# Two attentions of a transformer block: gate pieces later, output-projection pieces earlier, and a later wait for the values

**Profiler page.** One profiled execution on the slowest core, in us unless ns is written; L12 is line 12 of the kernel. 1 busy time (PEld: TensorE's weight loads), 2 busy tenths in 40 slices (PEclk: granted clock), 3 DMA queues, 4 the chain that ended last, 5 costly groups with the idle time before them and its releaser, 6 DMA issues. The chain is left out here.

```text
span 1516.1 us, 19776 instructions
## 1 busy us (share of the span) xinstructions
PE 1430.8 (94%) x6818; PEld 1140.0 (75%) x6818; DVE 977.8 (64%) x1523; ACT 737.8 (49%) x1265; POOL 259.2 (17%) x237
## 2 busy tenths in 40 slices
PE   6999899979989999999998999998999999999996
PEld 4777777767767888887886787777777878888774
DVE  6578786558697655654214758985474568888444
ACT  5335555543545544443114437775454346666332
POOL 3025533230350000000002000111120012222111
PEclk9999999989999999999999999999999999999998
DMA  9363333336512332322221332212223310000321
GB/s 384 97 247 99 95 125 125 97 99 221 189 61 84 100 93 93 101 83 84 97 97 57 118 97 64 63 50 98 75 92 98 97 56 15 29 29 29 125 70 69
DMA packets 39882, 151.67 MB, mean 100 GB/s; under 512 B 4784, under 2 KB 4928, under 8 KB 39040
## 3 DMA queue, kind: packets, MB, share of 16 engines
q1 hardware_dynamic: 29664, 105.92, 21.6%
q0 software_dynamic: 10144, 44.76, 8.2%
HBM read 144.37 MB, written 6.29 MB: 99 GB/s over the span
## 5 line engine op out<-in xcount | busy, mean ns | idle before, releaser
L668 PE MATMUL ps<-a_hi,w_hi 128*128 128x512 f32 x880 | 363.1, 413 | 16.3 <-issue 9.3
L669 PE MATMUL ps<-a_lo,w_hi 128*128 128x512 f32 x880 | 351.7, 400 | 0.0
L670 PE MATMUL ps<-a_hi,w_lo 128*128 128x512 f32 x880 | 351.5, 399 | 0.0
L1640 DVE TENSOR_TENSOR w_lo<-w_raw,w_hi 128x1024 fp32r<-128x1024 f32 x126 | 165.3, 1312 | 106.4 <-ACT w_hi L1154 105.9
L668 PEld LDWEIGHTS ps<-a_hi,w_hi 128*128 128x128 f32 x880 | 168.2, 191 | 59.8 <-issue 14.8
L670 PEld LDWEIGHTS ps<-a_hi,w_lo 128*128 128x128 f32 x880 | 167.8, 191 | 41.0
L669 PEld LDWEIGHTS ps<-a_lo,w_hi 128*128 128x128 f32 x880 | 168.3, 191 | 35.7 <-issue 0.5
L1154 ACT ACTIVATE w_hi<-w_raw 128x1024 fp32r<-128x1024 f32 x138 | 144.7, 1049 | 78.4 <-PE ps L670 56.3
L573 POOL TENSOR_TENSOR sq<-sq 128x512 f32<-128x512 f32 x36 | 49.6, 1377 | 533.4 <-ACT sq L1169 533.4
L668 PE MATMUL ps<-b_hi,w_hi 128*128 128x512 f32 x240 | 97.8, 407 | 0.4 <-DVE b_lo L2106 0.4
L670 PE MATMUL ps<-b_hi,w_lo 128*128 128x512 f32 x240 | 94.8, 395 | 0.0
(11 more groups left out here) (340 smaller groups left out, 2991.2 us busy)
## 6 DMA issues: line engine op xcount, KB each, us to landing
w_raw<-in_w SPq DMA_DIRECT2D x198, 512.0 KB, 3.5
ada_a<-in_ada POOLq DMA_DIRECT2D x16, 512.0 KB, 7.9
ada_g<-in_ada POOLq DMA_DIRECT2D x16, 512.0 KB, 3.8
ada_b<-in_ada POOLq DMA_DIRECT2D x16, 512.0 KB, 4.2
x_resid<-in_x POOLq DMA_DIRECT2D x2, 2048.0 KB, 10.4
pl_store<-pl_out POOLq DMA_DIRECT2D x2, 2048.0 KB, 11.5
pl<-pl_store POOLq DMA_DIRECT2D x2, 2048.0 KB, 9.3
alibi<-in_alibi POOLq DMA_DIRECT2D x16, 192.0 KB, 2.7
```

Source lines behind the costliest of these rows:

```text
L668: pe.matmul(o, w[0], r[0], start=start, stop=False, skip_group_check=skip)
L669: pe.matmul(o, w[0], r[1], start=False, stop=False, skip_group_check=skip)
L670: return pe.matmul(o, w[1], r[0], start=False, stop=stop, skip_group_check=skip)
L1640: dve.tensor_tensor(w_lo[:, n % SLOTS, :], raw, hi, ALU.subtract).then_inc(w_lo_done, 1)
```

**Timings so far.**

- time, median of 3: 1518.9 us (1517.69 to 1520.18)
- the profiled execution: 1517.88 us, span 1516.1 us
- granted TensorE clock, mean: 0.978 of full speed
- TensorE matmul busy: 1430.8 us (94%)
- VectorE busy: 977.8 us (64%)
- ScalarE busy: 737.8 us (49%)
- GpSimd busy: 259.2 us (17%)

**Task.**

```python
def token_mixer(h, w_in, b_in, rel_bias, w_attn_o, w_dw, b_dw, g_ln, b_ln,
                w_conv_o, b_conv_o, w_mix_o):
    z = h @ w_in + b_in
    splits = list(np.cumsum(IN_WIDTHS)[:-1])
    q, k, v, glu_a, glu_b, gate_a, gate_b = jnp.split(z, splits, axis=-1)
    a = chunked_rel_attention(q, k, v, rel_bias) @ w_attn_o
    u = glu_a * jax.nn.sigmoid(glu_b)
    u = causal_dwconv(u, w_dw, b_dw)
    u = jax.nn.silu(layer_norm(u, g_ln, b_ln))
    cb = u @ w_conv_o + b_conv_o
    y = jax.nn.sigmoid(gate_a) * a + jax.nn.sigmoid(gate_b) * cb
    return y @ w_mix_o
...
def windowed_gqa(u, w_in, sink, w_out):
    B_, S, _ = u.shape
    nb = S // BLOCK
    proj = u @ w_in
    q, k, v, z = jnp.split(proj, [A_WIDTH, A_WIDTH + A_KV_WIDTH, A_WIDTH + 2 * A_KV_WIDTH], axis=-1)
    q = q.reshape(B_, nb, BLOCK, A_KV_HEADS, A_GROUP, A_HEAD_DIM).swapaxes(0, 1)
    k = k.reshape(B_, S, A_KV_HEADS, A_HEAD_DIM)
    v = v.reshape(B_, S, A_KV_HEADS, A_HEAD_DIM)
    pad = ((0, 0), (BLOCK, BLOCK), (0, 0), (0, 0))
    kp = jnp.pad(k, pad)
    vp = jnp.pad(v, pad)
    scale = A_HEAD_DIM ** -0.5
    slopes = alibi_slopes(A_HEADS).reshape(A_KV_HEADS, A_GROUP)
    sink_l = sink.astype(jnp.float32).reshape(A_KV_HEADS, A_GROUP)
    qi = jnp.arange(BLOCK)
    kj = jnp.arange(3 * BLOCK)
    rel = (kj[None, :] - BLOCK) - qi[:, None]
    dist = jnp.abs(rel).astype(jnp.float32)
    in_window = jnp.abs(rel) <= WINDOW

    def block_fn(args):
        q_blk, b = args
        start = b * BLOCK
        k_blk = lax.dynamic_slice_in_dim(kp, start, 3 * BLOCK, axis=1)
        v_blk = lax.dynamic_slice_in_dim(vp, start, 3 * BLOCK, axis=1)
        s_pos = start - BLOCK + kj
        valid = in_window & ((s_pos >= 0) & (s_pos < S))[None, :]
        logits = jnp.einsum('bqkgd,bskd->bkgqs', q_blk, k_blk).astype(jnp.float32) * scale
        logits = logits - slopes[:, :, None, None] * dist
        logits = jnp.where(valid, logits, NEG_BIG)
        sink_col = jnp.broadcast_to(sink_l[None, :, :, None, None], logits.shape[:-1] + (1,))
        probs = jax.nn.softmax(jnp.concatenate([logits, sink_col], axis=-1), axis=-1)[..., :-1]
        return jnp.einsum('bkgqs,bskd->bqkgd', probs.astype(v_blk.dtype), v_blk)

    o = lax.map(block_fn, (q, jnp.arange(nb)))
    o = o.swapaxes(0, 1).reshape(B_, S, A_WIDTH)
    return (o * jax.nn.silu(z)) @ w_out
```

**Modification.** The `z` pieces move four steps later: the first four pieces of the first tile stay ahead of the banded loop, and steps 0 to 59 take the other 60. Steps 62 to 67 take six pieces of the first output tile. Behind the loop come six pieces of the second output tile, then the last two pieces of the first and of the second, then the other six tiles. ScalarE's and VectorE's gate work moves with the `z` tiles. In the first attention the wait for all value tiles goes from ahead of the loop to the third step of the values' product. One small product for the modulation vector (`mod_group(2)`) goes ahead of a wait.

```diff
--- before.py
+++ after.py
@@ -153,10 +153,14 @@
     return order
 
 
+Z_AHEAD = KT // 2
+OUT_FIRST, OUT_BLOCKS = KT * KT - Z_AHEAD + 2, 6
+
+
 def gate_piece(i):
 
 
-    return divmod(i, KT) if 0 <= i < KT * (KT - 1) else None
+    return divmod(i + Z_AHEAD, KT) if 0 <= i < KT * KT - Z_AHEAD else None
 
 
 def banded_tiles():
@@ -167,7 +171,7 @@
         if t == 0 and 2 <= h <= A_HEADS + 1:
             order.append(("o", h - 2))
         if gate_piece(i) is not None and gate_piece(i)[1] == KT - 1:
-            order.append(("z", gate_piece(i)[0] + 1))
+            order.append(("z", gate_piece(i)[0]))
     return order
 
 
@@ -381,8 +385,7 @@
         LT["a_q"] = plan(KT, tmp_w, tmps_a)
         LT["a_k"] = plan(2, R["k_a"])
         LT["a_v"] = plan(NT, R["v_a"])
-        LT["a_z"] = plan(1, R["z_t"])
-        tile2, z_at = {}, {0: LT["a_z"]}
+        tile2, z_at = {}, {}
         for kind, j in banded_tiles():
             tile2[kind, j] = len(evicted)
             if kind == "z":
@@ -787,6 +790,8 @@
                 pe.wait_ge(pt_ready, a.n0 + i + 1)
                 (h, t), j = a.step(i), i % 2
                 tile = a.lin(h // 2 * 2 + t // 2)
+                if a is attn1 and i == 2:
+                    pe.wait_ge(R["v"], NT)
                 if j == 0:
                     free_bank(tile)
                 o = ps[:, tile % LIN, 2 * P * j:2 * P * j + 2 * P]
@@ -888,7 +893,6 @@
             token_tiles(LT["v"], CH["v"], 4, A, D_ATTN, KT)
 
             pe.wait_ge(R["qk"], 8)
-            pe.wait_ge(R["v"], NT)
             pe.wait_ge(conv_step, FIRST_TAPS)
 
             def gate_blocks(blocks):
@@ -932,8 +936,8 @@
             pair_attention(attn1, mixer_rest, first_gates)
 
             pe.wait_ge(pt_ready, n1)
+            mod_group(2, acc_g)
             pe.wait_ge(R["o1"], H1 // 2)
-            mod_group(2, acc_g)
             for f in range(KT):
                 w = weights(CH["ac"] + f)
                 for j, src in enumerate(((qk_hi, qk_lo), (cv_hi, cv_lo))):
@@ -1031,48 +1035,53 @@
                 m = pe.transpose(ps[:, STAT_BANK, P * t:P * t + P], rs[:, 5 % 3, P * t:P * t + P], ident[:, :])
             m.then_inc(R["rcol_t"], 1)
             token_tiles(LT["a_v"], CH["a_v"], 2, A, 256, KT)
-            tiles("a_z", 1, A)
+
+            def z_block(f, k):
+
+                if k == 0:
+                    free_bank(z_at[f])
+                m = mm3(ps[:, z_at[f] % LIN, :], cols(weights(CH["a_z"] + f), P * k), (a_hi[:, k, :], a_lo[:, k, :]), k == 0, k == KT - 1, skip=True)
+                if k == KT - 1:
+                    m.then_inc(lin_done, 1)
+
+            for k in range(Z_AHEAD):
+                z_block(0, k)
             pe.wait_ge(R["q_a"], KT)
             pe.wait_ge(R["k_a"], 2)
             pe.wait_ge(R["v_a"], NT)
 
-            def gate_block(i):
-
-                piece = gate_piece(i)
-                if piece is None:
-                    return
-                f, k = piece[0] + 1, piece[1]
+            def out_block(l, src, o_ready, k, f=0):
+
+                pe.wait_ge(o_ready, k + 1)
                 if k == 0:
-                    free_bank(z_at[f])
-                    weights(CH["a_z"] + f)
-                slot = (CH["a_z"] + f) % SLOTS
-                m = mm3(ps[:, z_at[f] % LIN, :], cols((w_hi[:, slot, :], w_lo[:, slot, :]), P * k),
-                        (a_hi[:, k, :], a_lo[:, k, :]), k == 0, k == KT - 1)
+                    free_bank(LT[l + "_out"] + f)
+                w = weights(CH[l + "_out"] + f)
+                m = mm3(ps[:, (LT[l + "_out"] + f) % LIN, :], cols(w, P * k), (src[0][:, k, :], src[1][:, k, :]), k == 0, k == KT - 1, skip=True)
                 if k == KT - 1:
                     m.then_inc(lin_done, 1)
 
+            def gate_block(i):
+
+                if gate_piece(i) is not None:
+                    z_block(*gate_piece(i))
+                elif 0 <= i - OUT_FIRST < OUT_BLOCKS:
+                    out_block("a", B, R["o2"], i - OUT_FIRST)
+
             pair_attention(attn2, gate_block)
 
-            def out_block(l, src, o_ready, k):
-
-                pe.wait_ge(o_ready, k + 1)
-                if k == 0:
-                    free_bank(LT[l + "_out"])
-                w = weights(CH[l + "_out"])
-                m = mm3(ps[:, LT[l + "_out"] % LIN, :], cols(w, P * k), (src[0][:, k, :], src[1][:, k, :]), k == 0, k == KT - 1, skip=True)
-                if k == KT - 1:
-                    m.then_inc(lin_done, 1)
-
             def rest(l, src, after, o_ready, begun):
 
                 pe.wait_ge(pt_ready, n2 if l == "a" else n2 + 16 * NT)
-                for k in range(begun, KT):
-                    out_block(l, src, o_ready, k)
-                tiles(l + "_out", KT - 1, src, first=1)
+                for k in range(begun):
+                    out_block(l, src, o_ready, k, 1)
+                for f in range(2):
+                    for k in range(begun, KT):
+                        out_block(l, src, o_ready, k, f)
+                tiles(l + "_out", KT - 2, src, first=2)
                 added_squares(l + "_out")
                 tiles(l + "_gate", KT, after, R["in_g"], 0 if l == "a" else KT)
 
-            rest("a", B, A, R["o2"], 0)
+            rest("a", B, A, R["o2"], OUT_BLOCKS)
 
 
             def lora_norms(f):
@@ -1532,9 +1541,9 @@
             def gate_tanh(i):
 
                 f, k = divmod(i, KT)
-                if k == 1 and f + 1 < KT:
+                if k == Z_AHEAD + 1 and f + 1 < KT:
                     split(CH["a_z"] + f + 1 + WEIGHT_LEAD)
-                if k == 2 and f < KT:
+                if k == Z_AHEAD + 2 and f < KT:
                     act.wait_ge(R["z_t"], f + 1)
                     if f >= 2:
                         act.wait_ge(R["z_a"], f - 1)
@@ -2183,14 +2192,15 @@
             def gate_tile(i):
 
                 f, k = divmod(i, KT)
-                if k == 0 and f < KT:
+                if k == Z_AHEAD and f < KT:
                     dve.wait_ge(lin_done, z_at[f] + 1)
                     dve.scalar_tensor_tensor(z2[:, f, :], ps[:, z_at[f] % LIN, :], 0.5, r, ALU.mult, ALU.mult).then_inc(R["z_t"], 1)
-                if k == 2 and f + 1 < KT:
+                if k == Z_AHEAD + 2 and f + 1 < KT:
                     split(CH["a_z"] + f + 1 + WEIGHT_LEAD)
-                if k == 4 and f < KT:
-                    dve.wait_ge(R["z_sig"], f + 1)
-                    dve.scalar_tensor_tensor(z2[:, f, :], sq[:, f % 2, :], 1.0, z2[:, f, :], ALU.add, ALU.mult).then_inc(R["z_a"], 1)
+                if k == 0 and f:
+                    dve.wait_ge(R["z_sig"], f)
+                    dve.scalar_tensor_tensor(z2[:, f - 1, :], sq[:, (f - 1) % 2, :], 1.0, z2[:, f - 1, :], ALU.add, ALU.mult
+                                             ).then_inc(R["z_a"], 1)
 
             pair_attention(attn2, out2, gate_tile)
 
```

**After the run.** The edit saved 1.2% of the run time.

| | before | after |
|---|---|---|
| time, median | 1518.9 us | 1500.5 us |
| range of the runs | 1517.7 to 1520.2 us | 1498.7 to 1503.7 us |
| ratio after/before | | 0.9878, 95% interval 0.9863 to 0.9894 |
| the profiled execution | 1517.88 us, span 1516.1 us | 1502.27 us, span 1500.5 us |

What follows compares the result with a forecast made beforehand. The prediction took TensorE to bound the kernel. It summed 2.4 us at the first attention's start and 5.6 us at both ends of the banded attention to 8 us: 1511 us, with 1507 to 1515 as the range.

Steps and rivals of the forecast that it cites:

- the start of the first attention: Where the first attention begins: ending TensorE's 3.88 us wait at the last convolution tap starts the scores 2.4 us earlier.
- the two ends of the banded one: Start and last steps of the banded attention: 5 to 6 us gained together, entered in the sum as 5.6 us.
- the modulation product: The small product for the modulation vector: nothing was counted for it.
- where the change acts: Places priced: the first attention's start, the banded attention's start and last steps, and the output tiles behind it; 8 us.
- four gate pieces a step cover VectorE's later maxima: First attention's loop: VectorE finishes the values before taking maxima, but four gate pieces a step cover it.
- up to 1.7 us of slower clock: Last banded steps: the granted clock of 0.83 costs up to 1.7 us; with the pieces in, it should stay up.
- That deduction: Last banded steps: 1 to 2 us counted as lost, since pieces also delay the loop between the engines.
- The feared outcome: Last banded steps: VectorE sets the pace, ten pieces lengthen the loop, the 2.4 us are given back; about 1520 us.
- four gate pieces ahead of the loop are enough: Ahead of the banded attention: without four of eight pieces the scores start 2.7 us earlier, no longer than the values need.
- the six pieces of the second output tile cover the last pair of heads: Behind the banded attention: six pieces of the second tile cover the last pair of heads; no separate size given.

**Why the prediction was wrong in size: two of four places were left out of the sum.**

The main cause: the forecast priced two of the four places at which the change acts, the start of the first attention and the two ends of the banded one, at 8 us together. Alone, these two made the kernel 2.7 us (ratio 0.9982) and 7.3 us (0.9952) faster, 10.0 us together. The two others, the order of the output pieces behind the second layer's attention and the modulation product, alone made it 3.0 us (0.9980) and 4.1 us (0.9973) faster, 7.1 us that were not in the sum. The four ratios multiplied give 0.9887, and the whole change measured 0.9878 (0.9863 to 0.9894).

- **The step that failed most: where the change acts.** The prediction spoke of the output tiles behind the banded attention only. The rewritten function `rest` is called for both layers. Behind the second layer's attention six pieces of the first output tile were already placed in the loop, and the seventh waited 2.51 us for the last pair's low half, a row of the profile before. With six pieces of the second tile put ahead of it, TensorE has no wait there, and the projection takes 50.8 instead of 54.9 us. With this order alone the kernel took 1515.5 us against 1518.8; with the whole change but this order, 1505.3 us, 5.0 us more than with all of it.

- **The modulation product was counted as nothing.** It is small in its operands, one column for each of 16 matmuls. The timeline shows 2.07 us for them, at a place where TensorE had just waited 3.33 us for the first attention's outputs. Ahead of the wait the product is hidden in it: the stretch from the last values to the mixer's output projection took 3.6 us in each execution with the product ahead, and 5.5 to 7.0 us with it behind. Moved alone it made the kernel 4.1 us faster (2.6 to 5.8), more than its own duration. In that execution 1.3 us more came from the projection behind it, at full clock where 0.60 had been granted before; but in the execution of the whole change the clock there was 0.50 and that gain was missing. So some 2 us are shown to be the product's place, and what the other 2 are stays open.

- **The start of the first attention came out in size, not in every step, and so partly by luck.** The scores start 2.4 us earlier, as counted (26.56 to 24.16 us from the first value product). It was assumed that four gate pieces a step cover VectorE's later maxima, so that nothing is given back in the loop; with the wait moved alone TensorE's idle time in the loop grew from 10.1 to 11.7 us, at waits for VectorE. In that execution the loop still took 153.0 us, where it was 153.2, since the slower clock behind the 3.9 us wait was gone: from 172 to 176 us, 12 matmuls at a clock of 0.60 became 21 at full clock. With the whole change another stretch of the loop was at the lower clock, and the loop took 154.8 us. Alone, the part was worth 2.7 us by the medians (0.8 to 4.6), close to the 2.4 forecast, but by a balance of terms that the sum did not have.

- **The banded attention's two ends were sized too low, by what was not in the sum.** Ten pieces put into the last steps were to fill 5.7 us of idle time and to win back up to 1.7 us of slower clock, less 1 to 2 us by which the pieces would delay the loop: 5.6 us. That deduction came out: 1.9 us of idle time are left in the last steps. But a wait of 1.26 us near the loop's beginning, which no term of the sum had, went as well, and TensorE's busy time fell by 2.9 us where 1.7 were counted for the clock; where the other 1.2 us lie is not shown. The whole stretch, from the first gate piece to the gate projection, takes 7.8 us less (182.0 to 174.2), the same in each profiled execution. The feared outcome, that the pieces lengthen the loop by as much as they save, did not come. That four gate pieces ahead of the loop are enough, and that the six pieces of the second output tile cover the last pair of heads, came out as forecast: no wait is left at either place.

In the kernel before, windows of four microseconds behind waits of 2.5 to 3.9 us show a granted clock of 0.60: most of each is at the lower of the clock's two levels (1.2 of 2.4 GHz). There matmuls of 512 columns start 0.43 us apart, where they start 0.23 us apart at full clock. The same wait of 2.5 us had no such stretch behind it in two other executions. The Trainium skill, page "TensorE: Matmul & The Clock Gate", Part 1, says of this clock that "the default state is throttled, and activity releases the throttle", with half the rate as the lower level, and that the moment of the switch differs from run to run of one kernel. This case agrees on the level (a granted clock of 0.50 behind the modulation product with the whole change) and on the switch (the wait of 2.5 us with such a stretch behind it and without). What stays open is how much of the 18.4 us is clock on average: it can be read only for the executions that were profiled. Between the two of before and after, 6.3 of 15.6 us are busy time of the same matmuls, part of it in stretches that the change does not touch.

**What to carry to other kernels.**

Before pricing an edit to a helper, list every call of it and read the trace at each: one row of TensorE's waits named the place that was missed. A wait of the engine that bounds the kernel can be worth more than its length, so look at the granted clock and at the count of matmuls in the microseconds behind it; but count on the wait's length alone until a second execution shows the same clock: behind the modulation product it was back at 0.50 with the whole change. Independent work, even a product of one column, belongs ahead of a wait and not behind it.

**What was not expected of the hardware.**

- A stretch at the lower clock cannot be seen in busy time: from 172 to 176 us TensorE is busy for 4.00 of 4 us in the kernel before, with 12 matmuls at 0.60, and in the one with only the wait for the values moved, with 21 at 1.00.
- A product that writes one column is not free: 16 such matmuls took 2.07 us where they stood behind the wait, and 1.89 us ahead of it, about as long as nine matmuls of 512 columns (three pieces, 3 x 0.67 us). At the lower clock, with only the wait for the values moved, they took 3.54 us.
- The same kernel's executions spread by 5 us (1498.7 to 1503.7), while TensorE's idle time in a stage is the same to 0.1 us in kernels that share the stage's code (the stage between two marks of the banded attention: 4.08, 4.06, 4.09 and 4.08 us). What differs between executions is, among others, the clock granted in stages that no part of the change touches, as from the feed-forward part to the banded queries: 132.3 us before, 130.8 after, 133.2 with the modulation product put back, at 0.98, 1.00 and 0.97.
